# The HGRN2 recurrence's levels in pairs, each pair followed by a whole weight product

### Which function is being tuned?

```python
def hgrn2_mixer(x, w_in, lower_bound, hgrn_norm_g, w_out):
    q_raw, f_raw, i_in, z = jnp.split(x @ w_in, 4, axis=-1)
    f = lower_bound + (1.0 - lower_bound) * jax.nn.sigmoid(f_raw)
    q = jax.nn.silu(q_raw)
    k = 1.0 - f
    o = hgrn2_recurrence(heads(q), heads(k), heads(i_in), heads(jnp.log(f)))
    o = rms_norm(o, hgrn_norm_g) * jax.nn.silu(heads(z))
    return o.reshape(bsz, s, HGRN_WIDTH) @ w_out
# recurrence: S_t = diag(f_t) S_{t-1} + k_t v_t^T,  o_t = S_t^T q_t
```

### What does the change do?

- Keys and queries are no longer scaled in place. Two pairs of buffers (`KD2`, `QD`) take turns: levels 0 and 1 use pair 0, 2 and 3 pair 1, 4 and 5 pair 0, 6 and 7 pair 1. Level -1 reads the unscaled queries in `HQ`. The earlier doubles of `HQ`, `HK` and `HF` by parity of `hp` are gone.
- Going to levels 2, 4 and 6, DVE writes the scaled halves into the other pair, and ACT copies the halves that are not scaled (`ac_level_keep`, two copies of 128x256 for each of the three levels).
- DVE waits for PE's previous level only for odd levels (in-place scaling); for even ones it works into the other pair.
- PE's program runs the levels as (-1, 0), (1, 2), (3, 4), (5, 6), each pair followed by a whole product. Level 7 of the previous two heads follows (-1, 0), their `pe_attend` follows (1, 2), and their `pe_hg_norm` follows (3, 4). The last two heads have no later pair, and their end is written out.
- The order of the programs of ACT and DVE follows that: two levels at a time, their copies out of PSUM behind them, then a split.

```diff
-        HQ = [view(512 * i, 2, T) for i in range(2)]
-        HK = [view(1024 + 512 * i, 2, T) for i in range(2)]
-        HF = [view(2048 + 512 * i, 2, T) for i in range(2)]
+        HQ, HF = view(0, 2, T), view(2048, 2, T)
+        QD = [view(o, 2, T) for o in (512, 2560)]
+        KD2 = [view(o, 2, T) for o in (1024, 1536)]
         HT = view(3072, 2, T)
         TOT = BIG[:, 3584:4096]
         ATT = [view(4096 + 512 * i, 4, 128) for i in range(2)]
...
+        def side(lv):
+            return max(lv, 0) // 2 % 2
+
         def pe_level(pe, hp, lv):
-            i = hp % 2
-            q, k, b = HQ[i], HK[i], BL[lv]
+            q, k, b = QD[side(lv)] if lv >= 0 else HQ, KD2[side(lv)], BL[lv]
             if lv == -1:
                 pe.wait_ge(*S.hg.ve("k", hp))
             else:
                 pe.wait_ge(*S.hg.ve("uq", hp, lv))
+            if lv in (2, 4, 6):
+                pe.wait_ge(*S.hg.ac("kept", hp, lv))
...
                 nxt = pe_hg_proj(pe, hp + 1) if hp < 7 else pe_out_odd(pe)
-                for lv in range(-1, 8):
-                    pe_level(pe, hp, lv)
-                    if lv < (7 if hp < 7 else 5):
+                for pair in ((-1, 0), (1, 2), (3, 4), (5, 6)):
+                    for lv in pair:
+                        pe_level(pe, hp, lv)
+                    if hp:
+                        if pair[0] == -1:
+                            pe_level(pe, hp - 1, 7)
+                        if pair[0] == 1:
+                            pe_attend(pe, hp - 1)
+                        if pair[0] == 3:
+                            pe_hg_norm(pe, hp - 1)
+                    if hp == 7 and pair[0] == 5:
+                        part(pe, ("od", 0), YHL, 8, range(4), heads)
+                    else:
                         next(nxt)
-                    elif hp == 7:
-                        part(pe, ("od", 0), YHL, 8, range(2 * lv - 10, 2 * lv - 8), heads)
-                    if hp and lv == -1:
-                        pe_attend(pe, hp - 1)
-                    if hp and lv == 1:
-                        pe_hg_norm(pe, hp - 1)
+                        next(nxt)
+            pe_level(pe, 7, 7)
+            part(pe, ("od", 0), YHL, 8, range(4, 6), heads)
             pe_attend(pe, 7)
...
+        def ac_level_keep(ac, hp, lv):
+            w, i, o = 1 << (lv - 1), side(lv - 1), side(lv)
+
+            def pairs(x):
+                return x.rearrange("p m (b i s) -> p (m b) i s", i=2, s=w)
+
+            ac.wait_ge(*S.hg.ve("uq", hp, lv - 1))
+            ac.activation(pairs(KD2[o])[:, :, 1, :], pairs(KD2[i])[:, :, 1, :], ACT.Copy)
+            ac.activation(pairs(QD[o])[:, :, 0, :], pairs(QD[i])[:, :, 0, :], ACT.Copy).then_inc(S.hg.ac.tick("kept", hp, lv), 1)
...
+                if hp:
+                    ac_level_out(ac, hp - 1, 7)
+                    ac_hg_proj(ac, "z", hp)
+                ac_level_keep(ac, hp, 2)
+                if hp:
+                    after(ac, ("z", hp))
                 if hp < 7:
-                    next(nxt, None)
+                    ac_hg_proj(ac, "q", hp + 1)
+                ac_level_keep(ac, hp, 4)
+                if hp:
+                    ac_attend(ac, hp - 1)
+                after(ac, ("q", hp + 1) if hp < 7 else ("oc", 0))
+                if hp < 7:
+                    ac_hg_proj(ac, "f", hp + 1)
+                ac_level_keep(ac, hp, 6)
+                if hp:
+                    ac_hg_norm(ac, hp - 1)
+                after(ac, ("f", hp + 1) if hp < 7 else ("oc", 1))
+                if hp < 7:
+                    ac_hg_proj(ac, "v", hp + 1)
+                ac_level_out(ac, hp, 5)
+                ac_level_out(ac, hp, 6)
+                if hp:
+                    ac_hg_y(ac, hp - 1)
+                after(ac, ("v", hp + 1) if hp < 7 else ("oc", 2))
+            ac_level_out(ac, 7, 7)
...
+        def ve_hg_k(ve, hp):
+            ve.wait_ge(*S.hg.ve("f", hp))
+            if hp:
+                ve.wait_ge(*S.hg.pe("lv", hp - 1, 6))
+            ve.tensor_scalar(KD2[0], HF, -1.0, 1.0, ALU.mult, ALU.add).then_inc(S.hg.ve.tick("k", hp), 1)
+            ve.wait_ge(*evicted(("q", hp)))
+            ve.tensor_tensor(QD[0], HQ, HF, ALU.mult).then_inc(S.hg.ve.tick("uq", hp, 0), 1)
...
+            i, o = side(lv - 1), side(lv)
+            w = 1 << (lv - 1)
+            n0, n1 = T >> max(lv - 2, 0), T >> (lv - 1)
+            tot = HF.rearrange("p m t -> p (m t)") if lv == 1 else TOT[:, 512 - 2 * n0:512 - n0]
+
+            def pairs(x):
+                return x.rearrange("p m (b i s) -> p (m b) i s", i=2, s=w)
+
+            tp = tot.rearrange("p (b i) -> p b i", i=2)
+            if lv % 2:
                 ve.wait_ge(*S.hg.pe("lv", hp, lv - 1))
-                if lv == 1:
-                    ve.wait_ge(*own("ve"))
-                else:
-                    ve.wait_ge(*S.hg.ve("ut", hp, lv - 1))
-                ve.tensor_tensor(pairs(k)[:, :, 0, :], pairs(k)[:, :, 0, :], bc(tp[:, :, 1], w), ALU.mult)
-                ve.tensor_tensor(pairs(q)[:, :, 1, :], pairs(q)[:, :, 1, :], bc(tp[:, :, 0], w), ALU.mult).then_inc(S.hg.ve.tick("uq", hp, lv), 1)
-                if lv < 7:
-                    ve.tensor_tensor(TOT[:, 512 - 2 * n1:512 - n1], tp[:, :, 0], tp[:, :, 1], ALU.mult).then_inc(S.hg.ve.tick("ut", hp, lv), 1)
+            elif lv == 2 and hp:
+                ve.wait_ge(*S.hg.pe("lv", hp - 1, 7))
+            if lv == 1:
+                ve.wait_ge(*S.hg.ve("uq", hp, 0))
+            else:
+                ve.wait_ge(*S.hg.ve("ut", hp, lv - 1))
+            ve.tensor_tensor(pairs(KD2[o])[:, :, 0, :], pairs(KD2[i])[:, :, 0, :], bc(tp[:, :, 1], w), ALU.mult)
+            ve.tensor_tensor(pairs(QD[o])[:, :, 1, :], pairs(QD[i])[:, :, 1, :], bc(tp[:, :, 0], w), ALU.mult).then_inc(S.hg.ve.tick("uq", hp, lv), 1)
+            if lv < 7:
+                ve.tensor_tensor(TOT[:, 512 - 2 * n1:512 - n1], tp[:, :, 0], tp[:, :, 1], ALU.mult).then_inc(S.hg.ve.tick("ut", hp, lv), 1)
...
+                for lv in (1, 2):
                     ve_level(ve, hp, lv)
-                    if lv >= 0:
-                        ve_level_out(ve, hp, lv - 1)
-                    if lv < (7 if hp < 7 else 5):
-                        next(nxt)
-                        if hp < 7 and lv in (1, 5):
-                            side_ada(ve, n)
-                            n += 1
-                    if hp and lv == (3 if hp < 7 else 4):
-                        ve_hg_y(ve, hp - 1)
-                    if hp and lv == (4 if hp < 7 else 6):
-                        ve_hg_low(ve, hp - 1)
+                for lv in (-1, 0):
+                    ve_level_out(ve, hp, lv)
+                then(ve, ("z", hp))
                 if hp < 7:
-                    next(nxt, None)
+                    side_ada(ve, n)
+                    n += 1
+                for lv in (3, 4):
+                    ve_level(ve, hp, lv)
+                for lv in (1, 2):
+                    ve_level_out(ve, hp, lv)
+                if hp < 7:
+                    then(ve, ("q", hp + 1))
+                else:
+                    ve_residual(ve, ("oc", 0), True)
+                    then(ve, ("oc", 0))
+                for lv in (5, 6):
+                    ve_level(ve, hp, lv)
+                for lv in (3, 4):
+                    ve_level_out(ve, hp, lv)
+                if hp < 7:
+                    ve_hg_f(ve, hp + 1)
+                    then(ve, ("f", hp + 1))
+                    side_ada(ve, n)
+                    n += 1
+                else:
+                    ve_residual(ve, ("oc", 1), True)
+                    then(ve, ("oc", 1))
+                ve_level(ve, hp, 7)
+                if hp < 7:
+                    ve_hg_k(ve, hp + 1)
+                if hp:
+                    ve_hg_y(ve, hp - 1)
+                if hp < 7:
+                    then(ve, ("v", hp + 1))
+                else:
+                    ve_residual(ve, ("oc", 2), True)
+                if hp:
+                    ve_hg_low(ve, hp - 1)
```

More of the change, by code:

```diff
@@ L1614, in ac_layer_end @@
                 after(ac, ("gate", i, 3))
[L1616 to L1649, removed]
+        def ac_hg_proj(ac, w, hp):
+            i, key = hp % 2, (w, hp)
+            b = bank_of[key]
+            ac.wait_ge(*S.mm(key, 1))
+            if w == "q":
+                if hp == 0:
+                    ac.wait_ge(*S.res.ve("gate", 0, 3))
+                else:
+                    ac.wait_ge(*S.hg.pe("lv", hp - 1, 0))
+                t = ac.activation(HQ, two(b), ACT.Silu)
+            if w == "f":
+                if hp:
+                    ac.wait_ge(*S.hg.ve("f", hp - 1))
+                t = ac.activation(HT, two(b), ACT.Sigmoid)
+            if w == "v":
+                if hp >= 2:
+                    ac.wait_ge(*S.hg.pe("av", hp - 2))
+                t = ac.activation(HV[i], two(b), ACT.Copy)
+            if w == "z":
+                if hp >= 2:
+                    ac.wait_ge(*S.hg.ve("y", hp - 2))
```

(85 more changed lines are left out.)

### What did one profiled run look like?

How to read it: one execution, slowest core, us unless ns; L and a number is a source line. 1 busy time by engine, 2 the same in 40 slices (tenths; PEclk the granted TensorE clock), 3 DMA queues, 4 the chain that set the end, 5 groups by cost and what they waited for, 6 DMA issues and landing times.

```text
span 1287.8 us, 29823 instructions
## 1 busy us (share of the span) xinstructions
PE 1269.0 (99%) x13010; PEld 1155.8 (90%) x13010; DVE 971.0 (75%) x1533; ACT 746.9 (58%) x1019; POOL 28.3 (2%) x66
## 2 busy tenths in 40 slices
PE   9999998999999999999999999999999999999998
PEld 9999898899899999998988779888889998988887
DVE  6878767656778888887767988898787765886543
ACT  6776354464765656554565157877346885778431
POOL 0000000000000000000000000000000000000000
PEclk9999999999999999999999999999999999999999
DMA  8553445446475566555331335688874432675552
GB/s 317 188 176 122 163 167 199 165 150 235 151 272 205 221 215 217 198 200 186 140 131 69 112 134 214 225 318 319 313 285 144 162 132 99 237 257 207 190 188 66
DMA packets 34946, 247.51 MB, mean 192 GB/s; under 512 B 3904, under 2 KB 3904, under 8 KB 5504
## 3 DMA queue, kind: packets, MB, share of 16 engines
q1 hardware_dynamic: 29104, 204.96, 43.5%
q0 software_dynamic: 5712, 40.63, 8.7%
HBM read 244.53 MB, written 1.05 MB: 191 GB/s over the span
## 4 chain that ended last, share of the span: by engine, by line
PE 87%; DVE 7%; ACT 4%; issue 2%; POOL 0%; DVEq 0%; ACTq 0%; POOLq 0%
PE PS L510 17%; PE PS L426 10%; PE PS L427 9%; PE PS L428 9%; PE PS L511 9%; PE PS L527 5%; DVE WL L660 2%; PE PS L442 2%; ACT WH L627 2%; PE PS L444 2%; PE PS L443 2%; PE PS L1119 2%; PE PS L509 1%; PE PS L1051 1%; DVE BIG L305 1%
## 5 line engine op out<-in xcount | busy, mean ns | idle before, releaser
L660 DVE TENSOR_TENSOR WL<-RAW,WH 128x2048 fp32r<-128x2048 f32 x166 | 379.9, 2289 | 105.8 <-ACT WH L627 102.3
L627 ACT ACTIVATE WH<-RAW 128x2048 fp32r<-128x2048 f32 x166 | 316.8, 1909 | 144.5 <-PE PS L511 66.5
L426 PE MATMUL PS<-XW,WH 128*128 128x256 f32 x928 | 272.0, 293 | 0.0
L427 PE MATMUL PS<-XW,WH 128*128 128x256 f32 x928 | 263.5, 284 | 3.1 <-issue 3.1
L428 PE MATMUL PS<-XW,WL 128*128 128x256 f32 x928 | 263.4, 284 | 0.0
L427 PEld LDWEIGHTS PS<-XW,WH 128*128 128x128 f32 x928 | 178.8, 193 | 3.4 <-issue 3.3
L426 PEld LDWEIGHTS PS<-XW,WH 128*128 128x128 f32 x928 | 178.3, 192 | 3.7 <-issue 1.1
L428 PEld LDWEIGHTS PS<-XW,WL 128*128 128x128 f32 x928 | 178.4, 192 | 0.0
L510 PE MATMUL PS<-XW,WH 128*128 128x512 f32 x392 | 141.0, 399 | 0.3
L510 PE MATMUL PS<-YW,WH 128*128 128x512 f32 x368 | 129.9, 395 | 0.0
L305 DVE SCALAR_TENSOR_TENSOR BIG<-BIG,C 128x256 f32<-128x256 f32 (+2 forms) x232 | 103.0, 504 | 14.0 <-ACT BIG L1493 7.4
(11 more groups left out here) (438 smaller groups left out, 2562.2 us busy)
## 6 DMA issues: line engine op xcount, KB each, us to landing
RAW<-wst SPq DMA_DIRECT2D x191, 1024.0 KB, 4.8
BIG<-wad POOLq DMA_DIRECT2D x38, 1024.0 KB, 5.1
X<-xT SPq DMA_DIRECT2D x2, 512.0 KB, 4.8
RAW<-wst SPq DMA_DIRECT2D x2, 512.0 KB, 6.5
outT<-X SPq DMA_DIRECT2D x4, 256.0 KB, 4.3
K<-cst SPq DMA_DIRECT2D x1, 608.0 KB
CB<-crow SPq DMA_DIRECT2D x1, 512.0 KB
BIG<-pT POOLq DMA_DIRECT2D x2, 256.0 KB, 4.7
```

Of the source, the lines that this page charges most:

```text
L426: pe.matmul(o, h, hl[0][:, k0 + k, :], start=(k == 0), stop=False)
L427: pe.matmul(o, h, hl[1][:, k0 + k, :], start=False, stop=False)
L627: ac.activation(WH[p % NS][:, :], RAW[u % NR][:, :], ACT.Copy).then_inc(S.hi.tick(p), 1)
L660: ve.tensor_tensor(WL[p % NS][:, :], RAW[u % NR][:, :], WH[p % NS][:, :].bitcast(f32), ALU.subtract).then_inc(S.lo.tick(p), 1)
```

### How fast was the old version?

| | before |
|---|---|
| median of 3 runs | 1289.64 us (1288.76 to 1290.3) |
| profiled execution | 1289.62 us, span 1287.8 us |
| granted TensorE clock, mean of the span | 0.998 |
| PE busy | 1269.0 us (99%) |
| DVE busy | 971.0 us (75%) |
| ACT busy | 746.9 us (58%) |
| PE's share of the chain that ended last | 87% |
| recurrence, first to last matmul of line 1051 | 377.7 to 609.1 us |
| from one 256-column matmul to the next within a product, about | 0.12 us |

### Faster or slower?

Change in run time: +1.1%.

The changed kernel takes 1305.61 us (median of 4 runs, 1304.6 to 1306.98) against 1289.97 us for the kernel before in the same comparison: a ratio of 1.0113, with a 95% interval of 1.0096 to 1.0129. It is slower by about 15 us.

A forecast was written before the change was run, and what follows sets the result against it. PE was taken to bound the kernel in the recurrence. From 1289.6 us, minus 7.5 for fewer entries, minus 3 for waits, plus 2 for late output, gave about 1281; predicted 1281.5 us, 1276.5 to 1287 in 8 of 10 cases.

The forecast's parts named there:

- the price of a level by itself: PE, recurrence: each entry into small shapes costs 0.2 to 0.3 us; 32 fewer save 6.4 to 9.6 us, 7.5 taken.
- DVE and ACT keep up: Recurrence: the order of PE's work counts if both keep up; DVE's arithmetic about 26.1 us, new period near 29.2 us.
- room on ACT for 2.4 us of copies: ACT, each pair of heads: six added copies take an estimated 2.4 us, and ACT has room.
- three weight buffers: Weight splits: with three buffers a late split has a product's time to spare.
- The strongest way to the other side: DVE's and ACT's fixed orders chain; PE waits about 1.5 us per pair, more at the end: 1297 us; slower 0.08.
- 5.3 us in four places: PE's waits for scaled queries, probably at the last heads' short fillers; a longer filler saves perhaps 3 us.
- The 2 us of loss: Second last heads: their output is ready later than the partial product that reads it, 2 us lost.
- Two levels on DVE behind one product: DVE, each pair of levels: its two levels, about 1.9 us, have a whole product of 5.8 us to hide behind.

### Why was the prediction wrong?

The forecast was 1281.5 us, 8 us less than before, with a range from 1276.5 to 1287 us; the change took 1305.61 us.

**The main cause.** Each fp32 weight block is split in two: ACT makes the first part, and DVE makes the second from it. In the changed kernel ACT's program puts its four splits of each pair of heads behind work that waits for DVE, and for three of them DVE waits in its turn: the one behind the copies of the unscaled keys and queries (the kept halves) for level 4, the one behind those for level 6 with the norm, and the one behind the copy of the head output. DVE does its half of each split before it scales the next levels. So the two engines wait for each other in a closed ring, 33.43 us for each pair of heads (a turn), where PE's own work needs 29.20 us. DVE stood still for 2.50, 1.32 and 2.57 us in a turn, always for ACT's split. With these three splits moved ahead of the waits in ACT's program, and no instruction added or left out, the kernel took 1281.67 us, 0.9922 of the kernel before [0.9898, 0.9946], and PE waited nowhere in the recurrence. With only the last of them moved it took 1293.65 us.

**What was right: the price of a level by itself.** The prediction held that entering and leaving the small shapes costs PE 0.2 to 0.3 us, and that 32 such entries fewer give 6.4 to 9.6 us, 7.5 taken. The second level of a pair cost 0.28 us against 0.57 us alone. With the ring opened by moving the three splits, the turn was 29.20 us against 30.20 us in the kernel before, which over eight pairs of heads is 8.0 us. The Trainium skill, TensorEngine Tiling (Array Packing), Key Properties, says that a change of the tiling mode drains TensorE. The traces agree in this much: the entry takes 0.21 us and the exit 0.22 us where the step within a product is 0.12 us; no run separates a drain from other causes.

**What failed: "DVE and ACT keep up".** The forecast rested on the step that DVE and ACT are always in time, so that PE goes on setting the turn; in the changed kernel their ring of waits set it instead, at 33.43 us. The step was argued from busy time (DVE busy 26.1 of 30.20 us, room on ACT for 2.4 us of copies) and from three weight buffers that give a late split a product's time. These don't answer the question. Busy shares say nothing of the order in which two engines wait for each other. The buffers cover a split that is late against PE. They don't help DVE, which waits for ACT's half of the split in its own order, and does nothing for the next levels meanwhile. In the kernel before ACT's splits followed the products and ACT waited for PE alone; DVE waited 1.76 us for a matmul in each turn, and 2.35 us for a split. The Trainium skill, PSUM — Partial Sum Buffer, Engine vs sequencer instructions, has the queues of ScalarE and VectorE as strictly first in, first out. The traces agree: ACT stood 4.91 us before the copy of a kept half, with the split behind it that DVE was to need.

**The rival was named, and given too little.** The strongest way to the other side was just this chain of fixed orders, at 1297 us, with a chance of 0.08 for slower. It was sized at 1.5 us of waits for each pair of heads; PE waited 2.3 us in each steady turn (0.62 and 1.69 us), and the turn grew by 3.23 us. It is 4.23 us longer than PE's own work of 29.20 us: beside the 2.3 us of waits, the matmuls behind them ran at a lower clock and took about 1.6 us more (4.34 us from the second level's first matmul to the ninth of the next weight product, against 2.77 us with the clock up). Walking through one turn of ACT's and DVE's programs with the durations already at hand would have shown DVE's wait behind the head output: the copy of 0.63 us and the split of 1.90 us, one after the other.

**The account.** Over five steady turns the ring lost 5 x 3.23 = 16.2 us. The whole recurrence lost 15.0 us, so its start and its end together gave back some 1.2 us; how that divides between the first pairs of heads and the last ones, whose work is another, was not taken apart.

**A wait counted twice.** The prediction took 5.3 us in four places as PE's waits before levels, and 3 us of gain from them. That view counts matmuls and weight loads, which wait for the same event: PE waited 2.4 us in two places, before levels 2 and 4 of the last heads. They did go with the ring opened: from the first matmul of the levels to the last product of scores and values it took 10.1 us less than the kernel before, of which eight turns make 8.0 us. The 2 us of loss that were expected at the end, for a head output that comes late, were not seen: with the ring opened PE had no wait at all, and in the changed kernel its wait of 1.6 us there was for a weight split.

**Rivals that fell.** The lower clock of PE cost the kernel nothing: with four matmuls put into its stall the granted clock stayed at 1.00, and the turn was 33.44 us, the time 1309.08 us. The load of the added copies is a part: with them nearly gone the turn was 32.42 us and the kernel took 1298.78 us, still 1.0062 of the kernel before. Two levels on DVE behind one product are no limit either, since with the splits moved they were always in time.

### What carries over to other kernels?

Before two engines' programs are reordered by hand, walk one period of both in order, with durations, and look for a closed path of waits; its length sets a floor under the period whatever the engines' busy shares say. Work that a third engine or a load feeds (here the weight splits) goes ahead of work that waits for the partner, as soon as its own inputs are there. When all engines show idle time and the fullest one has a new wait, ask in the trace whether the releaser itself waits for the engine that waits for it.

### What did the runs show of the hardware?

- PE's granted clock fell to 0.50 of full speed (1.2 of 2.4 GHz) for some 3 us in a turn of the changed kernel, after it had stood idle for 0.62 us and 1.69 us with one level's matmuls between; the products of scores and values in it went at 0.43 us a step where 0.22 us is usual. With the second gap filled by four matmuls the clock stayed at 1.00, though the gap of 0.62 us was still there.
- The part ahead of the recurrence, the same in all programs, took 377.7 us in two profiled executions, 379.3 and 379.8 us in two others, and 382.5 us in the last two. From 210 to 220 us the granted clock was 1.00 in the first two, 0.90 and 0.94 in the next, and 0.68 and 0.69 in the last. Differences of this size between whole executions say nothing of an edit; the stretch that it touches has to be compared. Why the clock differed there stays open.
